# Weights ahead of x's second reading, a later SiLU, and linear attention spread over two steps in a two-layer hybrid decoder

## The chip, the cores and the metric

The kernel runs on the 8 cores of one Trainium2 chip. Each core computes the 128 output rows of its own eighth of the sequence, from all rows before them. The metric is the device time of the slowest core in microseconds, the median over runs. Engines: TensorE (matmul), VectorE, ScalarE, GpSimd, and SyncE, which issues the transfers.

## What is computed

Two layers over `x` of shape (1, 1024, 1024), float32. Layer 0 is the one that the change touches:

```python
hn = rmsnorm(h, norm_w)
proj = hn @ w_in                      # one projection, 3728 columns
gq, gk, gv, g_low, rw, gate = split(proj)
log_decay = log_sigmoid(g_low @ gk_up + gk_bias) / 16
o_a = gla_chunked(gq, gk, gv, log_decay)      # chunked gated linear attention, 4 heads
o_a = o_a * rsqrt(mean(o_a * o_a) + eps) * gla_norm_w
...                                   # RWKV-7: r, k, v, decay, a from rw
o_b = rwkv7_scan(r, decay, k, v, -kk, kk * a)  # S = S diag(w) + (S a^T) b + v^T k, 8 heads
o = concat(o_a, o_b) * silu(gate)
h = h + o @ w_out
```

Layer 1 is sliding-window attention with a gate and an output projection; then a last RMS norm. Only the last 256 rows of layer 0 (the tail) are needed for a core's output, and all rows before them only through the two recurrent states.

## The kernel before

The program is a row of blocks, each with an instruction list per engine in an order written out by hand; engines meet only through semaphores, and an engine's list runs in order. A core lays its rows so that its own 128 are the last of 1024, with zeros in front where there are fewer.

**`project0`** projects 30 weight tiles of 128 columns in the order `W0_ORDER`. The positions that matter here: 17 is the low-rank input, 18 and 19 the queries, 20 and 21 the keys of linear attention (over all 1024 rows), 22 to 25 its four gates and 26 to 29 its four values (both over the 256 rows of the tail only). Every tile is multiplied in a split form (a rounded high part and the rest, three products). For each position SyncE asks for the weights into one of two landing places (`landing`), ScalarE rounds them (`cast`, into `WH`), VectorE makes the low part (`low`, into `WL`), TensorE multiplies (`tile`), ScalarE copies the result out (`keep`, or `gate` with a SiLU). SyncE asks for position n only when the low part of n - 2 is made (`low_part(sp, n - 2)`). TensorE starts a tile only when the one two before it is kept.

VectorE's queue in this stretch is mostly the inversion of small triangular blocks (`invert`); the log decays, the scaling of queries and keys (`scale_gla`), the suffix products and the eight `low` calls are put between its rounds by a table (`between`, `lows_after`). The scaling needs both exponentials of ScalarE (`g_exp`).

The linear attention of the 768 rows before the tail is needed only as a state. It is formed from x itself: `x` is read a second time, in 6 blocks of 512 KB, into `XF`, over the place of the high part of the normed input (`HNH`), whose first 768 columns are free when tile 21 is done; the values' weights go into `WF` (four transfers). `far_sums(i)` multiplies block i with the decayed keys, `far_state` finishes the state.

**`run_chunks`** is the recurrence over 16 chunks of 64 rows, in steps c from -1 to 16. In each step every engine walks the same list of stages (`stages`), each with its own chunk number. TensorE's chain for a step is `u` (L1364), ScalarE's `keep_u` (L1576), TensorE's `state` (L1364), VectorE's `state` sum (L1507), then the next `u`. VectorE's `decay` (L1499) prepares the next sum. Every odd step also turns v (L1396), every step turns the decayed keys (L1403), which GpSimd makes (L962).

Between these lie the four tail chunks of linear attention: `turn_gla` (L1432) and `attend_gla` (L1417, L1422), kept by ScalarE (L1571) and VectorE (`keep_attention`, L1515); `products_gla` (L1441 to L1446) and `keep_gla`; the norm (`root_gla` on ScalarE L1611 and L1614, `norm_gla` on VectorE L1530 and L1532); `turn_gla_output` (L1454) and `gate_gla` (L1539). Before, chunk j has its turns in step 2 + j, its products in 3 + j, norm, turn and gate in 4 + j (the last chunk's turn and gate one step later). `r_products` (L1464) come in steps 6, 8, 10 and 11, kept by VectorE (L1545), and the outputs (`output`, L1388) in steps 13 to 16. `project_gla` (L1476) multiplies the gated linear attention with half of the output weights, three results of four matmuls of 512 columns, in steps 12, 13 and 14, into banks 4, 5 and 7; a fourth result is made in the next block.

Of the kernel before, what the change touches and what calls it, by code (L numbers as in the profile page):

```python
# [46 lines left out]
HEAD_SCALE = 0.125  # L47
Q_TILES = 8
NEG = -1.0e30
OUT_BANKS = (4, 5, 7, 0)  # L50
GATE_BANKS = (2, 3)
EARLY_GATES = 2
V_BANKS = (6, 7)
# [195 lines left out]
def project0(nc, sem, chain, PS, psum, x, XR, HNH, HNL, WR, WH, WL, RAW, gk_sb, scanm, A0, RT, BK, VT, QK, GV, SG, G, GG, XB, small, ident,  # L249
# [91 lines left out]
    with nc.Block() as block:  # L341
        @block.sync
        def _(sp):
            for t in range(TT):
                sp.dma_start(XR[:, t, :], x[:, t, :]).then_inc(row_in[t], 16)
                if t == 0:
                    for dst, src in const_loads:
                        sp.dma_start(dst[:], src).then_inc(const_in, 16)
                if t == 1:
                    for n in range(2):  # L350
                        sp.dma_start(landing(n), w0t[W0_ORDER[n]]).then_inc(w_in[n], 16)
            sp.dma_start(wup_sb, wup).then_inc(low_in, 16)
            for at_rows in glow_rows:
                sp.dma_start(gk_sb[at_rows], gkup).then_inc(low_in, 16)
            sp.dma_start(scanm[:], scan_d).then_inc(scan_in, 16)
            for n in range(2, W0_TILES):
                low_part(sp, n - 2)
                if n == at[W0_GLOW]:
                    sp.wait_ge(low_done, PAIRS)
                if n == at[W0_GLOW] + 2:  # L360
                    sp.wait_ge(mixed, 3 * PAIRS)
                sp.dma_start(landing(n), w0t[W0_ORDER[n]]).then_inc(w_in[n % 2], 16)
                t = n - at[W0_GLA + 3] - 3
                if t >= 0:
                    if t == 0:
                        sp.wait_ge(tile_done, at[W0_GLA + 3] + 1)
                    sp.dma_start(XF[:, :, t * P:(t + 1) * P], x[:, t, :].rearrange("p (k c) -> p k c", k=KT)).then_inc(x_in[t // 3], 16)
            for h in range(4):
                sp.dma_start(WF[:, :, h * P:(h + 1) * P], w0t[W0_GLA + 4 + h]).then_inc(wv_in, 16)
            sp.wait_ge(gz_done, GP)  # L370
            for dst, src in late_tables:
                sp.dma_start(dst, src).then_inc(late_in, 16)
# [22 lines left out]
        def _(pe):  # L395
# [151 lines left out]

            def far_sums(i):

                if i % 3 == 0:  # L550
                    pe.wait_ge(x_in[i // 3], 48)
                if i:
                    pe.wait_ge(gs_kept, i + 1)
                for k in ((6, 7, *range(6)) if i == 0 else range(KT)):
                    if i == 0 and k != 7:
                        pe.wait_ge(gs_kept, {6: 1, 0: 2, 1: 2, 2: 4, 3: 4, 4: 6, 5: 6}[k])
                    last = pe.matmul(PS[4 + k // 2][:, k % 2 * KEYS:(k % 2 + 1) * KEYS], XF[:, k, i * P:(i + 1) * P], far_keys[i],  # L557
                                     start=(i == 0 and k % 2 == 0), stop=(i == FAR - 1 and k % 2 == 1))
                    if i == FAR - 1 and k % 2:
                        last.then_inc(gs_prod, 1)  # L560
# [23 lines left out]
        def _(act):  # L584
# [25 lines left out]
            def cast(n):  # L610

                if CAST_HERE <= n < W0_TILES:
                    act.wait_ge(w_in[n % 2], 16 * (n // 2 + 1))
                    act.wait_ge(tile_done, n - 2)
                    act.activation(WH[:, n % 3], landing(n), ACT.Copy).then_inc(w_high, 1)

            def keep(n, dst, func, base=0, **kw):

                act.wait_ge(tile_done, n + 1)
                for bank, (c0, width) in zip(tile_bank[n % 2], spans(W0_ORDER[n])):  # L620
                    ins = act.activation(dst[:, c0 - base:c0 - base + width], bank[:, 0:width], func, **kw)  # L621
                ins.then_inc(tile_kept, 1)
# [12 lines left out]
            def gate(j):  # L635
                keep(at[W0_GATE + j], SG[:, j, :], ACT.Silu, base=T0)
# [81 lines left out]
                act.activation(l, l, ACT.Ln, bias=1.0).then_inc(gz_step, 1)  # L718
            keep(at[W0_GLA + 2], QK[:, 1, 0, :], ACT.Copy)
            cast(at[W0_GLA + 2] + 3)  # L720
            keep(at[W0_GLA + 3], QK[:, 1, 1, :], ACT.Copy)
            cast(at[W0_GLA + 3] + 3)
            for j in range(GP):
                z, l = (nrm, cum)[j], (e2, sw)[j]
                act.wait_ge(g_rel, j + 1)
                act.activation(l, z, ACT.Exp, scale=-1.0 / NORMALIZER)
                act.activation(GG[:, j, :], GG[:, j, :], ACT.Exp, scale=1.0 / NORMALIZER)
                act.activation(z, z, ACT.Exp, scale=1.0 / NORMALIZER).then_inc(g_exp, 1)
            for j in range(4):
                gate(j)  # L730
                cast(at[W0_GATE + j] + 3)
            act.wait_ge(g_scaled, 4)
            for j in range(4):
                keep(at[W0_GLA + 4 + j], GV[:, j, :], ACT.Copy)
                cast(at[W0_GLA + 4 + j] + 3)
                if j == 2:
                    act.wait_ge(gs_prod, 1)
                    for i in range(FAR):
                        act.activation(far_keys[i], PS[4 + i // 2][:, i % 2 * KEYS:(i % 2 + 1) * KEYS], ACT.Copy,
                                       scale=rs[:, i:i + 1]).then_inc(gs_kept, 1)  # L740
            for k in range(KT):
                if k % 2 == 0:
                    act.wait_ge(gs_prod, 2 + k // 2)
                act.activation(sums[k], PS[4 + k // 2][:, k % 2 * KEYS:(k % 2 + 1) * KEYS], ACT.Copy,
                               scale=col("norm0", k)).then_inc(gs_kept, 1)
# [492 lines left out]
def run_chunks(nc, sb, sem, chain, ctx, PS, A0, RT, BK, VT, QK, GV, G, GG, WS, small, ident, upward, tables_in, SG, KBG, GS, gla_norm,  # L1238
# [16 lines left out]
    R_STEPS = [TILES + i for i in (0, 2, 4, 5)]  # L1255
    STAGE_STEPS = [r - 2 for r in R_STEPS[:-1]] + [R_STEPS[-1] - 1]
    LAST = TAILS - 1
    GLA_AT = 2
    half_rows = (slice(0, C), slice(C, P))

    def buf(name, shape, dt=F):
# [28 lines left out]
    def after(eng, name, n):  # L1290

        if n > 0:
            eng.wait_ge(s[name], n)

    def stages(those):

        for stage, i, n in those:
            if 0 <= i < n:
                stage(i)

    def r_of(c):

        return R_STEPS.index(c) if c in R_STEPS else -1
# [20 lines left out]
    with nc.Block() as block:  # L1324
# [35 lines left out]
        def _(pe):  # L1360
# [106 lines left out]

            def project_gla(i):

                t, h = divmod(i, 2)  # L1470
                if i == 0:
                    pe.wait_ge(loads_in, 16 + 16 * len(loads))
                    after(pe, "ar_kept", TAILS)
                    after(pe, "g_gated", TAILS)
                for k in range(KT // 2):
                    pe.matmul(PS[OUT_BANKS[i]][:], SG[:, k, t * P:(t + 1) * P], W[:, k, h * HB:(h + 1) * HB],  # L1476
                              start=(k == 0), stop=False)

            for c in STEPS:
                g, r = c - GLA_AT, r_of(c)  # L1480
                stages(((u, c, NC), (output, c - 1 - NP, TAILS), (turn_v, (c + 1) // 2 if c % 2 else -1, NC // 2),
                        (turn_kb, c + 1, NC - 1),
                        (turn_gla_output, LAST if g - 3 == LAST else -1, TAILS),
                        (turn_gla, g, TAILS), (r_products, r if r == 2 else -1, TAILS), (state, c, NC - 1),
                        (products_gla, g - 1, TAILS), (turn_gla_output, g - 2, LAST), (r_products, r if r != 2 else -1, TAILS),
                        (attend_gla, g, TAILS),
                        (project_gla, c - NP, 2 * NT - 1)))

        @block.vector
        def _(dve):  # L1490
# [67 lines left out]
            ins.then_inc(s["zero_state"], 1)  # L1558
            dve.wait_ge(s["zero_state"], 1)
            for c in STEPS:  # L1560
                g, r = c - GLA_AT, r_of(c)
                stages(((gate_gla, LAST if g - 3 == LAST else -1, TAILS), (norm_gla, g - 2, LAST), (state, c, NC - 1),
                        (norm_gla, LAST if g - 2 == LAST else -1, TAILS),
                        (decay, c + 1, NC - 1),
                        (keep_r_products, r if r > 1 else -1, TAILS), (gate_gla, g - 2, LAST), (keep_gla, g - 1, TAILS),
                        (keep_output, c - 1 - NP, TAILS),                         (keep_attention, g, TAILS), (keep_r_products, r if r < 2 else -1, TAILS)))

        @block.scalar
        def _(act):
            def keep(dst, src, done):  # L1570
                act.activation(dst, src, ACT.Copy).then_inc(s[done], 1)  # L1571
# [43 lines left out]

            after(act, "zero_state", 1)
            for c in STEPS:
                g = c - GLA_AT
                stages(((keep_u, c, NC), (root_gla, g - 2, LAST), (keep_v, c + 1, NC), (keep_kb, c + 1, NC - 1),
                        (root_gla, LAST if g - 2 == LAST else -1, TAILS),  # L1620
                        (keep_gla_turn, g, TAILS), (stage_r, STAGE_STEPS.index(c) if c in STAGE_STEPS else -1, TAILS)))


# [646 lines left out]
```

## Time and profile before

| what | us |
|---|---|
| median of 3 runs | 531.5 (530.94 to 531.82) |
| the profiled execution: its time | 532.87 |
| its span, first to last instruction, slowest core (5) | 531.1 |
| spans of the eight cores | 524.4 to 531.1 |
| TensorE busy | 471.9 (89%) |
| VectorE busy | 344.9 (65%) |
| ScalarE busy | 275.8 (52%) |
| read from memory | 47.73 MB, 91 GB/s over the span |

The span and what lies around it, 1.8 us, make the profiled execution's time. All trace rows are of core 5, in microseconds from the start of the span. The stretches that the change touches are the end of `project0` (about 205 to 277) and `run_chunks` (345 to 423). A busy share is an average over stages with different limits; what a stage waits for is read from its own rows. A timeline row gives the start, the duration, the engine, the line, what is written and read, how many instructions were merged, and in brackets the engine's idle time before it and what ended that. A row of stretches gives the stretch, its length, the busy time of PE, PEld, DVE, ACT and POOL, the granted clock of TensorE as a share of full speed (0.50 is 1.2 GHz, 1.00 is 2.4 GHz), the DMA share and GB/s. A row of a transfer ends with the microseconds from its request to its landing.

### The profile page before, as it was taken

How to read it: one execution, taken by the hardware profiler on the slowest of the kernel's cores; microseconds unless marked ns; L12 is line 12 of the kernel's file. 1: busy time of each engine (PE TensorE's matmuls, PEld its weight loads, DVE VectorE, ACT ScalarE, POOL GpSimd, SP SyncE). 2: the span in 40 equal slices, each digit the busy share in tenths (PEclk: the TensorE clock that was granted, in tenths of full speed). 3: DMA queues.
4: the chain of work that ended last, by engine and by line, in shares of the span. 5: the costliest groups of instructions: out<-in, count | busy, mean ns of one | idle time of the engine just before them, and what ended most of it. 6: DMA issues, size and time to landing. Idle time of an engine off the chain costs nothing. (4 is left out here: it accounts for less than half of the span.)

```text
span 531.1 us, 12211 instructions; the slowest of 8 cores (524.4 to 531.1 us)
## 1 busy us (share of the span) xinstructions
PE 471.9 (89%) x5128; PEld 393.2 (74%) x5128; DVE 344.9 (65%) x680; ACT 275.8 (52%) x502; POOL 97.6 (18%) x104
## 2 busy tenths in 40 slices
PE   0989989799999999978998999778869998999995
PEld 0779667588787688978878889667756554898983
DVE  2764648893856699987965656447875276484472
ACT  3855966956858437453034555456775333123332
POOL 2301000000001430000013000065574000814501
PEclk9999999989999999989997989969999999999999
DMA  8901122121212321389300000080000096577301
GB/s 217 322 6 33 48 79 79 41 80 40 80 40 80 85 76 39 87 238 237 84 3 4 4 4 4 2 317 4 3 1 2 1 309 246 158 226 254 118 1 41
DMA packets 21831, 49.05 MB, mean 92 GB/s; under 512 B 2096, under 2 KB 13456, under 8 KB 21264
## 3 DMA queue, kind: packets, MB, share of 16 engines
q1 hardware_dynamic: 21776, 48.26, 29.6%
q8 instruction: 41, 0.67, 0.5%
q14 instruction: 14, 0.11, 0.1%
HBM read 47.73 MB, written 0.52 MB: 91 GB/s over the span
## 5 line engine op out<-in xcount | busy, mean ns | idle before, releaser
L242 PE MATMUL ps<-HNH,WH 128*128 128x256 f32 (+2 forms) x208 | 65.0, 335 | 6.5 <-ACT SG L621 3.6
L242 PE MATMUL ps<-HNL,WH 128*128 128x256 f32 (+2 forms) x208 | 63.5, 328 | 0.0
L242 PEld LDWEIGHTS ps<-HNH,WH 128*128 128x128 f32 x208 | 41.0, 197 | 15.0 <-issue 8.1
L962 POOL TENSOR_TENSOR KBG<-BK,G 64x256 f32<-64x256 f32 x60 | 37.4, 643 | 77.5 <-PE ps L1403 76.4
L233 PE MATMUL ps<-HNH,WH 128*128 128x512 f32 (+2 forms) x144 | 49.9, 346 | 0.0
L233 PE MATMUL ps<-HNL,WH 128*128 128x512 f32 (+2 forms) x144 | 48.6, 338 | 0.0
L233 PE MATMUL ps<-HNH,WL 128*128 128x512 f32 (+2 forms) x144 | 48.6, 338 | 0.0
L242 PEld LDWEIGHTS ps<-HNL,WH 128*128 128x128 f32 x208 | 41.2, 198 | 2.8
L245 PE MATMUL ps<-HNH,WL 128*128 128x256 f32 (+2 forms) x208 | 37.4, 323 | 1.0 <-DVE WL L818 1.0
L245 PEld LDWEIGHTS ps<-HNH,WL 128*128 128x128 f32 x208 | 31.5, 194 | 4.2 <-DVE WL L818 1.4
L233 PEld LDWEIGHTS ps<-HNH,WH 128*128 128x128 f32 x144 | 27.7, 192 | 4.6 <-issue 2.0
L630 ACT ACTIVATE RAW<-ps,par 128x512 f32<-128x512 f32 (+1 forms) x22 | 14.2, 648 | 31.0 <-PE ps L233 31.0
L233 PEld LDWEIGHTS ps<-HNL,WH 128*128 128x128 f32 x144 | 27.5, 191 | 2.9
L233 PEld LDWEIGHTS ps<-HNH,WL 128*128 128x128 f32 x144 | 27.6, 192 | 2.6
L1507 DVE TENSOR_TENSOR VSU<-VQ,ps 64x256 f32<-64x256 f32 x30 | 12.5, 417 | 22.3 <-PE ps L1364 22.1
L404 PE MATMUL ps<-ident,BK 128*128 128x128 f32 x64 | 10.8, 317 | 16.2 <-DVE BK L756 15.8
L386 POOL TENSOR_TENSOR WL<-SG,WH 128x1024 fp32r<-128x1024 f32 x1 | 2.4, 2386 | 120.0 <-PE ps L233 120.0
L1576 ACT ACTIVATE VSU<-ps 64x256 f32<-64x256 f32 x32 | 12.1, 379 | 20.5 <-PE ps L1364 19.9
L404 PEld LDWEIGHTS ps<-ident,BK 128*128 128x128 f32 x64 | 8.1, 159 | 18.1 <-issue 12.4
L557 PE MATMUL ps<-VQ,XF 128*128 128x256 f32 x96 | 20.9, 379 | 0.0
L1588 ACT ACTIVATE VSU<-ps 64x512 f32<-64x512 f32 x32 | 18.9, 590 | 3.2 <-PE ps L1396 2.6
L1879 POOL CAST WO1H<-BK 128x1024 fp32r<-128x1024 f32 x8 | 8.5, 1063 | 65.5 <-POOLq L1647 48.1
(314 smaller groups left out, 1166.4 us busy)
## 6 DMA issues: line engine op xcount, KB each, us to landing
WR<-in_w0t SPq DMA_DIRECT2D x15, 512.0 KB, 4.2
GV<-in_w1t SPq DMA_DIRECT2D x10, 512.0 KB, 5.1
BK<-in_x SPq DMA_DIRECT2D x8, 512.0 KB, 11.7
A<-in_w0t SPq DMA_DIRECT2D x8, 512.0 KB, 4.1
WO<-in_wout SPq DMA_DIRECT2D x1, 4096.0 KB, 14.8
BK<-in_wout SPq DMA_DIRECT2D x1, 4096.0 KB, 22.4
W1B<-in_w1t SPq DMA_DIRECT2D x8, 512.0 KB, 5.2
RAW<-in_w0t SPq DMA_DIRECT2D x6, 512.0 KB, 4.8
```

The source lines that it names most:

```text
L233: last = pe.matmul(out, a, b, start=(k == 0 and i == 0), stop=(k == n - 1 and i == 2))
L242: pe.matmul(out, ah, b, start=(k == 0 and i == 0), stop=False)
L245: last = pe.matmul(out, lows(k)[0], highs(k)[1], start=False, stop=(k == n - 1))
L386: ins = pool.tensor_tensor(WL[:, n % 2], landing(n), WH[:, n % 3].bitcast(F), ALU.subtract)
L404: last = pe.transpose(PS[4 + g % 4][:, j * P:(j + 1) * P], XR[:, 2 * i + j, k * P:(k + 1) * P], ident[:])
L557: last = pe.matmul(PS[4 + k // 2][:, k % 2 * KEYS:(k % 2 + 1) * KEYS], XF[:, k, i * P:(i + 1) * P], far_keys[i], start=(i == 0 and k % 2 = ...
L630: act.activation(RAW[:, n % 2, c0 + 1:c0 + 1 + width], bank[:, 0:width], ACT.Copy, scale=mu)
L962: last = pool.tensor_tensor(KBG[d % 2][rows, :, at_half, :], BK[rows, i, :, cols(d)], G[rows, :, d:d + 1].to_broadcast([C, PAIRS, C]), ALU ...
L1507: ins = dve.tensor_tensor(of_parity(VS[(c + 1) % 2][rows], e), SD[rows], by_pair(BANK_S, rows), ALU.add)
L1576: ins = act.activation(of_parity(VU[c % 2][rows], e), by_pair(BANK_U, rows), ACT.Copy)
L1588: ins = act.activation(dst, of_parity(v, e).unsqueeze(1).to_broadcast([C, 2, PAIRS, C]), ACT.Copy)
L1879: pool.tensor_copy(high[:, k, :], raw[:, k, :]).then_inc(wo1_split, 1)
```

## The change

In `project0`: SyncE asks for the weights of all positions first; the six blocks of x follow the last of them (they stood one behind each of positions 24 to 29), with a semaphore for the first two blocks and one for the other four (three and three before). ScalarE's first exponentials go ahead of the keep of tile 21, the second ones behind the keep of the first gate and the rounding of position 25; the four gates are kept as they are, and one SiLU over all four follows when the last tile is kept.

In `run_chunks`: chunk j of linear attention has its turns in step 1 + 2j, its products in 2 + 2j, its norm in 3 + 2j, its turn and gate in 4 + 2j. The three results of the projection are made in two parts each, of two matmuls, one part per step from 10 to 15; the first waits for the gate of the last chunk, the fifth for the last r products; banks are used in another order. The order of the stages inside a step changes with it.

```diff
-OUT_BANKS = (4, 5, 7, 0)
+OUT_BANKS = (7, 5, 4, 0)
...
                 sp.dma_start(landing(n), w0t[W0_ORDER[n]]).then_inc(w_in[n % 2], 16)
-                t = n - at[W0_GLA + 3] - 3
-                if t >= 0:
-                    if t == 0:
-                        sp.wait_ge(tile_done, at[W0_GLA + 3] + 1)
-                    sp.dma_start(XF[:, :, t * P:(t + 1) * P], x[:, t, :].rearrange("p (k c) -> p k c", k=KT)).then_inc(x_in[t // 3], 16)
+            sp.wait_ge(tile_done, at[W0_GLA + 3] + 1)
+            for t in range(FAR):
+                sp.dma_start(XF[:, :, t * P:(t + 1) * P], x[:, t, :].rearrange("p (k c) -> p k c", k=KT)).then_inc(x_in[t > 1], 16)
...
-                if i % 3 == 0:
-                    pe.wait_ge(x_in[i // 3], 48)
+                if i in (0, 2):
+                    pe.wait_ge(x_in[i // 2], (32, 64)[i // 2])
...
-            keep(at[W0_GLA + 3], QK[:, 1, 1, :], ACT.Copy)
-            cast(at[W0_GLA + 3] + 3)
-            for j in range(GP):
+            def exponents(j):
+
                 z, l = (nrm, cum)[j], (e2, sw)[j]
                 act.wait_ge(g_rel, j + 1)
                 act.activation(l, z, ACT.Exp, scale=-1.0 / NORMALIZER)
                 act.activation(GG[:, j, :], GG[:, j, :], ACT.Exp, scale=1.0 / NORMALIZER)
                 act.activation(z, z, ACT.Exp, scale=1.0 / NORMALIZER).then_inc(g_exp, 1)
+
+            exponents(0)
+            keep(at[W0_GLA + 3], QK[:, 1, 1, :], ACT.Copy)
+            cast(at[W0_GLA + 3] + 3)
             for j in range(4):
-                gate(j)
+                keep(at[W0_GATE + j], SG[:, j, :], ACT.Copy, base=T0)
                 cast(at[W0_GATE + j] + 3)
+                if j == 0:
+                    exponents(1)
...
+            act.wait_ge(tile_kept, W0_TILES)
+            act.activation(SG[:, 0:4, :], SG[:, 0:4, :], ACT.Silu)
...
-    GLA_AT = 2
+    GLA_AT = 1
+    PROJECT_AT = 10
...
+    def gla_of(c, later=0):
+
+        n = c - GLA_AT - later
+        return n // 2 if n % 2 == 0 else -1
...
             def project_gla(i):
 
+                i, part = divmod(i, 2)
                 t, h = divmod(i, 2)
-                if i == 0:
+                if i == 0 and part == 0:
                     pe.wait_ge(loads_in, 16 + 16 * len(loads))
+                    after(pe, "g_gated", TAILS)
+                if i == 2:
                     after(pe, "ar_kept", TAILS)
-                    after(pe, "g_gated", TAILS)
-                for k in range(KT // 2):
+                for k in range(part * KT // 4, (part + 1) * KT // 4):
...
-                g, r = c - GLA_AT, r_of(c)
+                g, r = gla_of(c), r_of(c)
                 stages(((u, c, NC), (output, c - 1 - NP, TAILS), (turn_v, (c + 1) // 2 if c % 2 else -1, NC // 2),
                         (turn_kb, c + 1, NC - 1),
-                        (turn_gla_output, LAST if g - 3 == LAST else -1, TAILS),
                         (turn_gla, g, TAILS), (r_products, r if r == 2 else -1, TAILS), (state, c, NC - 1),
-                        (products_gla, g - 1, TAILS), (turn_gla_output, g - 2, LAST), (r_products, r if r != 2 else -1, TAILS),
+                        (products_gla, gla_of(c, 1), TAILS), (turn_gla_output, gla_of(c, 3), TAILS), (r_products, r if r != 2 else -1, TAILS),
                         (attend_gla, g, TAILS),
-                        (project_gla, c - NP, 2 * NT - 1)))
+                        (project_gla, c - PROJECT_AT, 2 * (2 * NT - 1))))
...
-                stages(((gate_gla, LAST if g - 3 == LAST else -1, TAILS), (norm_gla, g - 2, LAST), (state, c, NC - 1),
-                        (norm_gla, LAST if g - 2 == LAST else -1, TAILS),
+                stages(((state, c, NC - 1),
+                        (norm_gla, gla_of(c, 2), TAILS),
                         (decay, c + 1, NC - 1),
-                        (keep_r_products, r if r > 1 else -1, TAILS), (gate_gla, g - 2, LAST), (keep_gla, g - 1, TAILS),
+                        (keep_r_products, r if r > 1 else -1, TAILS), (gate_gla, gla_of(c, 3), TAILS), (keep_gla, gla_of(c, 1), TAILS),
...
-                stages(((keep_u, c, NC), (root_gla, g - 2, LAST), (keep_v, c + 1, NC), (keep_kb, c + 1, NC - 1),
-                        (root_gla, LAST if g - 2 == LAST else -1, TAILS),
+                stages(((keep_u, c, NC), (keep_v, c + 1, NC), (keep_kb, c + 1, NC - 1),
+                        (root_gla, gla_of(c, 2), TAILS),
```

## Rows read from the trace of the kernel before

**Rows 1.** Stretches: engines' busy time, granted clock, DMA share, GB/s

```profile
220.00:252.00 32.00, 26.47 (x207) 25.88 (x206) 26.73 (x69) 18.21 (x29) 0.00 (x0) 0.95 0.88 215
229.60:232.40 2.80, 2.79 (x13) 2.80 (x14) 2.56 (x11) 1.08 (x2) 0.00 (x0) 0.50 0.97 325
```

**Rows 2.** SyncE's timeline: requests for weight positions 25 and 29

```profile
221.91 0.34 SPq L362 DMA_DIRECT2D RAW<-in_w0t  x1
...
241.22 0.33 SPq L362 DMA_DIRECT2D RAW<-in_w0t  x1
```

**Rows 3.** Time to landing: positions 24 (asked 213.10), 25, 29; x (asked 241.59)

```profile
WR<-in_w0t SPq DMA_DIRECT2D x1, 512.0 KB, 4.1
...
RAW<-in_w0t SPq DMA_DIRECT2D x1, 512.0 KB, 7.2
...
RAW<-in_w0t SPq DMA_DIRECT2D x1, 512.0 KB, 6.3
XF<-in_x SPq DMA_DIRECT2D x1, 512.0 KB, 7.7
```

**Rows 4.** Timelines of ScalarE, VectorE and TensorE, end of project0

```profile
226.73 1.04 ACT L728 ACTIVATE GV<-GV 128x1024 f32<-128x1024 f32 x1
...
227.90 0.76 DVE L900 TENSOR_TENSOR VQ<-VQ,GV 128x256 f32<-128x256 f32 x2 [1.68 <-ACT GV L728]
...
229.61 0.55 PE L242 MATMUL ps<-HNH,WH 128*128 128x256 f32 x1 [3.58 <-ACT SG L621]
...
251.98 20.89 PE L557 MATMUL ps<-VQ,XF 128*128 128x256 f32 x96
```

**Rows 5.** TensorE's timeline, steps 3 to 5 of the recurrence (start, duration, ...)

```profile
360.76 0.69 PE L1364 MATMUL ps<-VSU,WS 128*64 128x64 f32 x16 [0.61 <-DVE VSU L1507]
...
362.89 0.63 PE L1364 MATMUL ps<-VSU,KB 128*64 128x64 f32 x16
363.45 0.44 PE L1441 MATMUL ps<-VTOK,GA 64*64 64x128 f32 x4
...
364.81 0.40 PE L1417 MATMUL ps<-VQ 64*64 64x64 f32 x8
...
367.62 0.66 PE L1432 MATMUL ps<-ident,GV 128*64 128x128 f32 x8 [0.97 <-DVE GA L1515]
...
370.13 0.44 PE L1454 MATMUL ps<-ident,KTOK 128*128 128x128 f32 x2
```

**Rows 6.** ScalarE's timeline: last keep of step 3, a square of step 4

```profile
363.37 0.58 ACT L1571 ACTIVATE KB<-ps 128x512 f32<-128x512 f32 x1
...
367.17 0.31 ACT L1611 ACTIVATE KTOK<-KTOK 128x128 f32<-128x128 f32 x1 [0.30 <-DVE GV L1525]
```

**Rows 7.** Single lines of VectorE: ns minimum/median/maximum, first and last start

```profile
L1532 DVE TENSOR_SCALAR KTOK<-KTOK,small x8: 273/464/661, 368.4 to 387.2; 128x128 f32<-128x128 f32 x8
...
L1499 DVE TENSOR_TENSOR VQ<-VSU,G x30: 409/422/920, 346.0 to 411.7; 64x256 f32<-64x256 f32 x30
```

**Rows 8.** TensorE's timeline, steps 10 to 16

```profile
393.63 0.69 PE L1364 MATMUL ps<-VSU,WS 128*64 128x64 f32 x16 [1.23 <-DVE VSU L1507]
...
397.68 0.69 PE L1364 MATMUL ps<-VSU,WS 128*64 128x64 f32 x16 [1.23 <-DVE VSU L1507]
...
399.83 1.10 PE L1464 MATMUL ps<-WS,BK 128*64 128x64 f32 x32
401.23 0.69 PE L1364 MATMUL ps<-VSU,WS 128*64 128x64 f32 x16 [0.29 <-DVE VSU L1507]
...
403.39 3.70 PE L1476 MATMUL ps<-WO,SG 128*128 128x512 f32 x8
...
420.15 2.19 PE L1388 MATMUL ps<-WS,VSU 128*64 128x64 f32 x64
```

**Rows 9.** VectorE's timeline, step 10

```profile
396.57 0.85 DVE L1507 TENSOR_TENSOR VSU<-VQ,ps 64x256 f32<-64x256 f32 x2 [1.72 <-PE ps L1364]
...
398.34 0.69 DVE L1545 TENSOR_TENSOR WS<-ps,upward 128x512 f32<-128x512 f32 x1
```

More of the change, by code:

```diff
@@ L1560, in _ @@
             for c in STEPS:
-                g, r = c - GLA_AT, r_of(c)
-                stages(((gate_gla, LAST if g - 3 == LAST else -1, TAILS), (norm_gla, g - 2, LAST), (state, c, NC - 1),
-                        (norm_gla, LAST if g - 2 == LAST else -1, TAILS),
+                g, r = gla_of(c), r_of(c)
+                stages(((state, c, NC - 1),
+                        (norm_gla, gla_of(c, 2), TAILS),
                         (decay, c + 1, NC - 1),
-                        (keep_r_products, r if r > 1 else -1, TAILS), (gate_gla, g - 2, LAST), (keep_gla, g - 1, TAILS),
+                        (keep_r_products, r if r > 1 else -1, TAILS), (gate_gla, gla_of(c, 3), TAILS), (keep_gla, gla_of(c, 1), TAILS),
                         (keep_output, c - 1 - NP, TAILS),                         (keep_attention, g, TAILS), (keep_r_products, r if r < 2 else -1, TAILS)))
@@ L1617, in _ @@
             for c in STEPS:
-                g = c - GLA_AT
-                stages(((keep_u, c, NC), (root_gla, g - 2, LAST), (keep_v, c + 1, NC), (keep_kb, c + 1, NC - 1),
-                        (root_gla, LAST if g - 2 == LAST else -1, TAILS),
+                g = gla_of(c)
+                stages(((keep_u, c, NC), (keep_v, c + 1, NC), (keep_kb, c + 1, NC - 1),
+                        (root_gla, gla_of(c, 2), TAILS),
                         (keep_gla_turn, g, TAILS), (stage_r, STAGE_STEPS.index(c) if c in STAGE_STEPS else -1, TAILS)))
```

## The prediction

> **What bounds the kernel now.** I read the stretches first, then the queue of SyncE, the time each transfer took to land, and last the timelines of the two stages that the diff touches. The stages are separate blocks, so a stage's gain counts only where it moves that stage's last instruction.
>
> Stage one is the end of `project0`, from 220 to 252 us. TensorE works 26.5 of 32 us there, the DMA engines are 88% busy and the granted clock averages 0.95 [rows 1]. A weight tile is asked for only when VectorE has made the low part of the tile two before it; then it must land, be rounded by ScalarE (`cast`) and split again. This ring, not TensorE, sets the pace: position 29, the last, is asked for at 241.22 [rows 2]. The longest hole of TensorE, 3.58 us, ends at 229.61, when ScalarE at last keeps the first gate, behind all six exponentials and the SiLU's table [rows 4]. The stage's end is `far_sums`, 20.9 us from 251.98 without a gap, then `far_state`; nothing in the change shortens those.
>
> Stage two is `run_chunks`. A step is u, keep u, state product, state sum, next u. An odd step without other work takes 401.23 - 397.68 = 3.55 us, and TensorE idles 1.23 us before such a u [rows 8]. Two things lengthen steps: linear attention, all four parts of which fall on each of steps 4 and 5, and projection, whose row of four matmuls stands in front of the next u.
>
> **Stage one, worked out.** Undisturbed weights land in 4.1 us; position 25, queued behind a block of x, took 7.2, and position 29, with a block of x in front of it, 6.3 [rows 3]. With x behind all weights, position 25 lands at 221.91 + 4.1 = 226.0 instead of 229.1. That is 3 us better, but look who waits: the new queue of ScalarE is keep gate 0, cast 25, then `exponents(1)`. So the last exponential (two of 1.04 us and a small one, 2.1 together [rows 4]) ends at 226.0 + 1.1 + 2.1 = 229.2, where it ended 226.73 + 1.04 = 227.8. VectorE's scaling, which started at 227.90 after a wait of 1.68, starts at 229.35, 1.45 later. Behind it in VectorE's queue stand the low parts of 25, 26 and 27, which release the requests for 27, 28 and 29. Position 29 is therefore asked for at 241.22 + 1.45 = 242.7, and lands 4.1 later, at 246.8, if nothing disturbs it; before, it landed 6.3 after its request, at 247.5. The early gain is spent in one queue and paid back by a faster landing: 0.7 us at most.
>
> Bounds for its landing: 4.1 and 6.3, hence 246.8 to 249.0; nothing stands in front of it any more, so I take 247.2. The trace shows x slowing a weight that it stands ahead of; whether x behind a weight slows it can't be read here. The Trainium skill's page "DMA: Bandwidth & Descriptors", section "Queues, rings and completion order", says that each DMA engine takes a queue's descriptors in ring order; by that the weight keeps 4.1 and the stage gains about 0.3.
>
> After landing come a cast (1024 columns, 1.04 as in [rows 4]) and a keep of 256 columns, about 0.4; the last tile could start at 248.4 to 250.6, and not before the turns of the far keys are over, near 248.7; it was about 249.0. From 247.2 it is 248.8, 0.2 sooner, which I count as no change. The moved SiLU is one pass over 1024 columns plus one table load, about 2.4 us, after tile 29 on a ScalarE that has nothing to do until the far sums end; cost 0, and 2.4 if that cover were gone. `exponents(0)` moves ahead of tile 21's keep into ScalarE's idle time, cost 0. The late tables move behind x and WF in SyncE's queue, to about 265 or 270; their first reader is in the next block, behind the far sums. TensorE's clock fell to 0.50 for 2.8 us after the 3.58 hole [rows 1, 4]; the new holes are shorter, about 1 to 2 us each, so I expect none of it, a gain that the ring hides.
>
> Now x itself, 512 KB a block. It is the first thing that `far_sums` waits for, and it is asked for 20 us later. Before, the last x landed at 241.59 + 7.7 = 249.3, 1.8 after position 29 [rows 3]; at the 215 GB/s of the whole stage a block takes 2.44 [rows 1]. From 247.2 the second block lands at 250.8 to 252.1, just in time for 252; the sixth, six blocks after the weight, at 258.0 to 261.8. It is needed two sixths into the far sums, at 251.98 + 6.95 = 258.9. So 0 to 2.9 us of stall; 1.8 is the spacing of two transfers in a full queue, as here, so I take 0. Sum of stage one: 0, bounds -0.3 and +2.9.
>
> **Linear attention over two steps.** Steps 3 to 9 took 393.63 - 360.76 = 32.9 us [rows 5, 8]. Work now splits so: odd steps 1 to 7 hold the turns and the attention matrix of chunk j and the norm of chunk j-1; even steps hold the products of j and turn and gate of j-1.
>
> An odd step: u to state product takes 2.13 [rows 5], 0.5 more than without the eight transposes, and the rest of the loop is unchanged: 3.55 + 0.5 = 4.0. The attention product lies in the wait for the state sum.
>
> An even step: products wait until VectorE has kept the attention matrix (such a wait cost 0.97 us at 367.62 [rows 5]). In the odd step ScalarE finishes its keeps at 363.95 - 360.76 = 3.2 and then squares and roots (two squares of 0.31 with their read-outs and a root, about 1.0), to 4.2 [rows 6]. Then VectorE normalises, decays, and keeps the matrix (0.3). Normalising is two instructions of 0.27 to 0.66 and a reciprocal of 0.17, decaying two of 0.41 to 0.92 [rows 7]: 0.7 to 1.5 and 0.8 to 1.8. The long ends lie beside GpSimd's work; here GpSimd's decayed keys are done before the norm starts, so I take 0.85 and 0.9. The matrix is kept at 4.2 + 0.85 + 0.9 + 0.3 = 6.25, that is 2.25 into the even step. Products take 364.81 - 363.45 = 1.36 and the two transposes 0.4 [rows 5], and the next u can go at 4.05. Steps 6 and 8 have the products with r behind them, 1.0 more: 5.05.
>
> Steps 3 to 9 come to 3 x 4.0 + 3.55 + 4.05 + 2 x 5.05 = 29.7, against 32.9: -3.2. Step 1 now has the eight transposes at half clock, up to 1.0; I take +0.75. Sum: -2.4. With the short ends the products follow the state product at once and even steps are 3.85 and 4.85: -3.5 with step 1 at 0.3. With the long ends the matrix is kept 1.55 later, even steps are 5.6 and 6.6: +2.2.
>
> **Projection in six parts.** Half the old row is 3.70 / 2 = 1.85 us [rows 8]. Steps 12, 13 and 14 had four matmuls after the state product; the next u was free 1.9 after that product starts, the matmuls end 0.6 + 3.7 after it: about 2.3 lost each. With two matmuls, 0.55 is lost: -1.8 each, -5.4 for three. But three new steps get a part.
>
> Step 10 is where the diff hurts. The first part waits for the gate of the last chunk (`g_gated`), and that gate is made in step 10 too. In VectorE's queue the sum of the state (start 396.57), the decay and the r products (0.69 from 398.34) come first, and only at 399.03 would the gate of 0.48 run [rows 9]: 399.5, that is 5.9 after the step's start at 393.63. TensorE stands at that wait, and behind it in its queue stands u of step 11, ready at 397.68. It goes at 399.6 + 1.85 = 401.4: +3.7.
>
> Step 11 has turns of v, and r products from 399.83 for 1.0; then 1.85 of projection. Its next u, at 401.23 before, would go at 402.7: +1.5. In step 15 the last part stands between two output products which ran back to back (2.19 from 420.15 [rows 8]): +1.8, nothing covers it. Sum: 3.7 + 1.5 + 1.8 - 5.4 = +1.6; bounds +1.0 (the gate half a microsecond sooner) and +3.0 (the clock, below). New bank order: every bank is free by its first part, cost 0.
>
> **Sum.** 0 - 2.4 + 1.6 = -0.8. On the profiled execution's 532.87 that is 532.1; its time lies 1.4 above the median of the runs shown, so the forecast is 531.5 - 0.8 = 530.7. Its own range, half a microsecond on each of the two larger terms, is 529.8 to 531.7.
>
> **Rivals.**
> (a) The hidden loss, on the other side: x comes late. At 2.44 us a block `far_sums` stalls 2.9 before its third block: -0.8 + 2.9 = +2.1, 533.6. It decides from a spacing of 2.27 up, where the stall of 1.9 makes the whole a loss over 1.06. For it: six blocks and four of WF now stand in one unbroken queue, and the DMA engines were 88% busy. Against: the one spacing read from a full queue, 1.8.
> (b) VectorE's queue in even steps stays as long as the far ends of [rows 7]: +2.2 + 1.6, so 535.3; half way, -0.1 + 1.6 or 533.0. For it: those durations occur in these same steps now. Against: GpSimd's work ends earlier in the step.
> (c) The clock falls in step 10, after TensorE has stood 2.8 us. The nearest rows: after 3.58 us of standing it was granted 0.50, 1.2 GHz, for 2.8 us [rows 1, 4], which lost 1.4: 530.7 + 1.4 = 532.1. The Trainium skill says the same in "TensorE: Matmul & The Clock Gate", "What's actually happening": throttled is the default and activity releases it. Against: the hole is shorter than the one that did it.
> (d) Faster: the short ends hold and the far sums gain their 0.3, -3.5 + 1.6 - 0.3 = -2.2: 529.3. For it: the decay took 0.42 an instruction at the median.
>
> **How the numbers follow.** Forecast 0.48 (of which 0.20 below -1.06), (a) 0.11, (b) 0.11 (at its half way), (c) 0.14, (d) 0.16. What a measurement can tell is about 0.2%, 1.06 us. Faster: 0.20 + 0.16 = 0.36. Slower: (a) and (b), 0.22. Within: 0.28 + 0.14 = 0.42. The range takes in (d), (c) and half of (b), and is cut just below (a): 529.0 to 533.5.
>
> **What would show it.** In the trace after: position 25 landing in 4.1 us but VectorE's scaling starting near 229.35; the last request near 242.7; `far_sums` starting within 0.5 of 251.98 and, if I am right, no gap before its third block. In the recurrence, odd steps of 4.0, even ones near 4.05, and step 10 near 7.7 us with TensorE idle before the first projection, released by the gate. I am wrong if even steps run past 5, if `far_sums` shows a wait on x, or if step 10 is shorter than 6.

## The result, and the profile after

| what | us |
|---|---|
| before, median of 11 runs on the same chip | 532.94 (530.94 to 535.57) |
| after, median of 11 runs | 535.48 (533.52 to 537.64) |
| ratio after to before | 1.0052, interval 1.0028 to 1.0076 |
| the profiled execution of after: its time; its longest span (core 4) | 537.64; 535.3 |

The change costs some 2.5 us, where -0.8 was forecast. Some executions of a kernel run slower on one half of the chip; every ratio and every mean span below leaves them out. Three terms made that sum, so three stretches were measured in both traces, each as the mean over the eight cores:

| stretch | before | after | difference | forecast |
|---|---|---|---|---|
| end of tile 21 to end of the far sums | 52.01 | 54.34 | +2.3 | 0 |
| u of step 1 to u of step 10 | 40.92 | 37.97 | -2.95 | -2.4 |
| u of step 10 to the first product of the next block | 30.44 | 34.48 | +4.0 | +1.6 |

Their sum is 3.4 us, inside the interval of the ratio (1.5 to 4.0 us). The middle term held within 0.55. The first and the last were sized wrongly.

**Stage one.** Core 4 of after, requests on SyncE (answers to [rows 2]): position 25, position 29, and x behind it in one row.

```profile
223.14 0.33 SPq L362 DMA_DIRECT2D RAW<-in_w0t  x1
...
244.22 0.33 SPq L362 DMA_DIRECT2D RAW<-in_w0t  x1
244.59 12.78 SPq L365 DMA_DIRECT2D XF<-in_x  x6
```

Timelines of ScalarE, VectorE and TensorE of the same core (answers to [rows 4]):

```profile
227.72 1.06 ACT L613 ACTIVATE WH<-RAW 128x1024 fp32r<-128x1024 f32 x1 [2.91 <-DMA RAW<-in_w0t]
...
229.74 1.04 ACT L725 ACTIVATE GV<-GV 128x1024 f32<-128x1024 f32 x1
...
230.91 0.76 DVE L905 TENSOR_TENSOR VQ<-VQ,GV 128x256 f32<-128x256 f32 x2 [3.47 <-ACT GV L725]
...
231.19 0.36 PE L242 MATMUL ps<-HNH,WH 128*128 128x256 f32 x1 [1.05 <-ACT SG L619]
...
256.04 22.67 PE L555 MATMUL ps<-VQ,XF 128*128 128x256 f32 x96 [2.46 <-DMA XF<-in_x]
```

Read it as the prediction walked it. ScalarE stands at the rounding of position 25 until its weights land, so its second exponentials end at 230.78, and VectorE's scaling waits for them. That wait is 2.79 to 3.76 us on the eight cores, 3.16 in the mean, where it was 1.68 [rows 4]: 1.5 us later, as worked out. TensorE's hole shrinks from 3.58 us to 1.05. The ring pays: measured from the end of tile 21, position 29 is asked for after 22.40 us in the mean, 20.95 before. Then the transfers bill once more: the last row is the far sums' start, held 2.46 us by x. On other cores the wait comes inside the far sums. TensorE of core 0, whose far sums were one row without a gap before (20.89 us, as in [rows 4]):

```profile
250.33 7.07 PE L555 MATMUL ps<-VQ,XF 128*128 128x256 f32 x32
259.70 14.08 PE L555 MATMUL ps<-VQ,XF 128*128 128x256 f32 x64 [2.30 <-DMA XF<-in_x]
```

Six of eight cores stand there for 0.68 to 2.58 us, in front of the third block, which waits for all of the other four. Transfers of core 0, with the time to landing (answers to [rows 3]): position 29 (asked for at 241.45), the first block of x (241.82), the last (249.06 or later; landed at 259.7, when the wait above ends).

```profile
RAW<-in_w0t SPq DMA_DIRECT2D x1, 512.0 KB, 4.0
XF<-in_x SPq DMA_DIRECT2D x1, 512.0 KB, 5.4
...
XF<-in_x SPq DMA_DIRECT2D x1, 512.0 KB, 10.6
```

The weight lands at 245.45 and the first block at 247.2: 1.8 us behind it, just the spacing of [rows 3]. The other five blocks take 12.5 us, 2.5 each. Core 0 is the slowest here: by the same rows of all eight cores the five take 2.0 to 2.5 us each, 2.2 in the mean. And 1.8 is no fixed gap: the first block comes 1.7 to 2.8 us behind the weight on the eight cores, and in the trace of before the block behind position 29 came 1.6 to 4.1 us behind it. Stretches of core 0, from the first far sum to the third block (columns as in [rows 1]):

```profile
250.33:257.40 7.07, 7.07 (x34) 5.89 (x32) 6.67 (x15) 2.72 (x3) 0.00 (x0) 1.00 0.91 219
257.40:259.70 2.30, 0.00 (x1) 0.00 (x1) 2.15 (x7) 0.00 (x0) 0.00 (x0) 1.00 0.83 218
```

At 219 GB/s a block of 524 KB takes 2.4 us; [rows 1] had nearly the same rate, 215 GB/s. On core 4 the clock fell after the wait. A stretch of that core, after its 2.46 us of waiting:

```profile
256.00:264.00 8.00, 7.96 (x29) 6.73 (x30) 7.52 (x18) 0.37 (x1) 0.00 (x0) 0.79 0.89 243
```

TensorE is busy all the time there, at a mean clock of 0.79, and the far sums take 22.67 us instead of 20.89. The other seven cores, with waits of up to 2.58 us, kept the full clock there.

**The recurrence.** TensorE of core 4, steps 3 and 4, and from step 10 on (answers to [rows 5] and [rows 8]; L1375 is u and state product, L1452 the products of linear attention, L1489 the projection):

```profile
364.46 0.69 PE L1375 MATMUL ps<-VSU,WS 128*64 128x64 f32 x16
...
368.48 0.69 PE L1375 MATMUL ps<-VSU,WS 128*64 128x64 f32 x16 [0.64 <-DVE VSU L1519]
...
370.02 0.69 PE L1375 MATMUL ps<-VSU,KB 128*64 128x64 f32 x16 [0.27 <-ACT VSU L1588]
370.64 0.44 PE L1452 MATMUL ps<-VTOK,GA 64*64 64x128 f32 x4
...
372.46 0.69 PE L1375 MATMUL ps<-VSU,WS 128*64 128x64 f32 x16
...
393.85 0.69 PE L1375 MATMUL ps<-VSU,WS 128*64 128x64 f32 x16 [1.23 <-DVE VSU L1519]
...
400.06 3.11 PE L1489 MATMUL ps<-WO,SG 128*128 128x512 f32 x4 [3.03 <-DVE SG L1551]
403.10 1.12 PE L1375 MATMUL ps<-VSU,WS 128*64 128x64 f32 x16
...
406.73 1.98 PE L1489 MATMUL ps<-WO,SG 128*128 128x512 f32 x4
408.64 0.69 PE L1375 MATMUL ps<-VSU,WS 128*64 128x64 f32 x16
```

Steps 3 and 4 take 368.48 - 364.46 = 4.02 and 3.98, and in step 4 the products follow the state product without a wait. Step 10 takes 9.25. TensorE stands 3.03 us in front of the first part, and when it goes, part and u take 3.11 and 1.12 where the same rows take 1.98 and 0.69 a step later. VectorE of the same core (answers to [rows 9]) shows why it stands: sum, decay and r products go ahead of the gate, as in the prediction.

```profile
396.79 0.85 DVE L1519 TENSOR_TENSOR VSU<-VQ,ps 64x256 f32<-64x256 f32 x2 [0.44 <-PE ps L1375]
397.68 1.12 DVE L1511 TENSOR_TENSOR VQ<-VSU,G 64x256 f32<-64x256 f32 x2
398.83 0.69 DVE L1557 TENSOR_TENSOR WS<-ps,upward 128x512 f32<-128x512 f32 x1
399.44 0.47 DVE L1551 SCALAR_TENSOR_TENSOR SG<-ps,par,SG 128x256 f32<-128x256 f32 x1
```

One core of eight, core 7, stands just as long and keeps its clock; its step 10 takes 8.10 us:

```profile
392.69 1.95 PE L1489 MATMUL ps<-WO,SG 128*128 128x512 f32 x4 [3.03 <-DVE SG L1551]
```

### The profile page after: what moved, and what is told of

Same layout as the page of the kernel before. It is cut to its first block and busy times, and to the rows that moved or that the text cites. A ratio compares the mean times of both kernels' runs of the same rounds, so it can differ in the third digit from the quotient of the medians.

```text
span 535.0 us, 12212 instructions; the slowest of 8 cores (526.2 to 535.3 us)
## 1 busy us (share of the span) xinstructions
PE 475.1 (89%) x5128; PEld 392.8 (73%) x5128; DVE 342.2 (64%) x680; ACT 276.0 (52%) x503; POOL 98.4 (18%) x104
## 5 line engine op out<-in xcount | busy, mean ns | idle before, releaser
L555 PEld LDWEIGHTS ps<-VQ,XF 128*128 128x128 f32 x96 | 18.1, 190 | 4.1 <-DMA XF<-in_x 1.8
```

## The experiments

The time is that of the slowest core, and whether a core runs a stretch at half clock varies: step 1 of the changed kernel took 3.99 to 4.07 us on four cores at full clock, and 5.30 to 6.18 on the other four at a mean clock of 0.50 to 0.73. So beside the ratio stands a second measure: the mean of the eight cores' spans over the same runs (5 to 9 of each kernel, 13 or 14 of before), minus that of before; its standard error is 0.3 to 0.5 us.

| kernel | ratio to before | interval | mean span, us |
|---|---|---|---|
| e1, the new front alone | 1.0041 | 1.0005 to 1.0077 | +2.4 |
| e2, the new recurrence alone | 0.9999 | 0.9972 to 1.0027 | +0.8 |
| e3, e2 with two gates for the first part | 0.9905 | 0.9879 to 0.9931 | -4.0 |
| e4, e2 with the wait filled | 0.9976 | 0.9951 to 1.0001 | -1.2 |
| e5, e1 with two blocks of x earlier | 1.0046 | 1.0007 to 1.0084 | +1.8 |
| e6, e1 with the old ScalarE | 1.0036 | 0.9993 to 1.0078 | +1.1 |
| e7, e3 from step 9 on | 0.9896 | 0.9843 to 0.9949 | -5.2 |
| e8, e7 with a third front | 0.9896 | 0.9847 to 0.9945 | -6.8 |
| e9, the changed kernel with two gates | 0.9982 | 0.9945 to 1.0019 | -1.3 |
| e10, the front of e8 alone | 0.9994 | 0.9958 to 1.0031 | -1.1 |

The fronts by their traces, from the end of tile 21, mean of the eight cores, in us. The front of before is in five of the profiled kernels (before, e2, e3, e4, e7), whose far sums end after 51.2 to 52.4: so far is one execution to be trusted, and their mean is the one to compare with.

| front | position 29 asked for | far sums start | take | end |
|---|---|---|---|---|
| before, five kernels | 20.95 | 30.81 | 20.89 | 51.70 |
| after | 22.40 | 31.79 | 22.55 | 54.34 |
| e1 | 22.31 | 31.38 | 22.30 | 53.68 |
| e5 | 22.31 | 31.88 | 20.89 | 52.77 |
| e6 | 20.94 | 30.29 | 22.07 | 52.36 |
| e10 | 19.30 | 29.23 | 20.89 | 50.12 |

**e1 and e2: each half alone.** e1 has the diff of `project0` and the recurrence of before; e2 the diff of `run_chunks` and the front of before.

> Only the first block's part of the change (weights first, x behind them, the exponentials and the SiLU moved); the recurrence as before. Theory L (x comes late): the far sums wait for x at their start and before their third block, their end lies about 2.3 us later than before, counted from the end of tile 21, mean over the cores; time +1.5 to +3 us against the kernel before. Rival N (the first block is neutral, as forecast, and the recurrence holds the whole loss): 0, within 1 us, no wait on x.

> Only the recurrence's part of the change. Theory L with a gain of 3 us in steps 1 to 9 and a loss of 4 in steps 10 to 16: about +1 us against before. Rival N: the whole loss of the change, +2.7 us.

The losses are two and separate. The front alone costs 0.41%, and its far sums wait for x as in the changed kernel. The recurrence alone loses little: its steps 1 to 9 take 36.97 us where step 1 runs at full clock (39.94 before), and from step 10 on it takes 34.5 (30.44 before), so -2.97 and +4.1 leave about +1. The mean span shows +0.8; the ratio, 0.9999, does not show it.

**e3 and e4: what the wait in step 10 costs.** The first result of the projection uses the first half of the tail's rows, and so only the first two gates. e3:

```diff
                 if i == 0 and part == 0:
                     pe.wait_ge(loads_in, 16 + 16 * len(loads))
+                    after(pe, "g_gated", TAILS // 2)
+                if i == 1 and part == 0:
                     after(pe, "g_gated", TAILS)
```

e4 keeps the wait for all four gates and fills it with three matmuls (six in the trace's count, as the two of a part are four there) whose result the first part overwrites:

```diff
+                    after(pe, "g_gated", TAILS // 2)
+                    for k in range(3):
+                        pe.matmul(PS[OUT_BANKS[i]][:], SG[:, k, 0:P], W[:, k, 0:HB], start=True, stop=True)
                     after(pe, "g_gated", TAILS)
```

> The recurrence's part alone, but the first projection waits for two gates instead of four (its rows are those of the first two chunks), and the third part waits for all four. Theory W (TensorE's standing at the wait for the last gate is what makes step 10 long): step 10 falls from 9.6 to about 5.0 us, no half clock behind it, steps 10 to 16 end at or below 30.4 us; time about -3.5 us against before. Rival P (six parts cost what they cost, the wait is only where the time shows): step 10 above 7 or the time not below before.

> The recurrence's part alone, the wait for all four gates kept, but three matmuls of 512 columns whose result is overwritten fill TensorE's standing time (extra work that changes nothing in the result). Theory C (of the 4 us lost in steps 10 to 16, about 2 are the clock that falls because TensorE stands): step 10 at 7.7 to 8.0 us at full clock, step 11 at 5.1, time 2 us below the recurrence's part alone. Rival Q (the queue behind the wait is all of it, the clock is not): step 10 stays at 9 or more, or grows by the filling.

TensorE of e4, core 1: the filling, the rest of the wait, the part at full clock, the next u.

```profile
388.77 2.74 PE L1482 MATMUL ps<-WO,SG 128*128 128x512 f32 x6
391.87 1.98 PE L1487 MATMUL ps<-WO,SG 128*128 128x512 f32 x4 [0.36 <-DVE SG L1549]
393.79 0.69 PE L1370 MATMUL ps<-VSU,WS 128*64 128x64 f32 x16
```

TensorE of e3, core 3: step 10 without the wait.

```profile
389.52 0.69 PE L1370 MATMUL ps<-VSU,WS 128*64 128x64 f32 x16 [1.22 <-DVE VSU L1516]
...
392.55 1.88 PE L1486 MATMUL ps<-WO,SG 128*128 128x512 f32 x4
394.36 0.69 PE L1370 MATMUL ps<-VSU,WS 128*64 128x64 f32 x16
```

Step 10 takes 9.6 to 9.8 us on all cores of e2, 393.79 - 385.75 = 8.04 on all of e4, 4.84 on all of e3. From its u to the next block it is 34.5, 32.86 and 29.65 us. So 1.7 us of the loss is clock, given back by useless work, and 3.2 us is the queue behind the wait. In the mean span e4 stands 2.0 us below e2; the intervals of their two ratios overlap.

**e5 and e6: which part of the front.** e5 is e1 with x divided:

```diff
+                t = n - (W0_TILES - 3)
+                if 0 <= t < 2:
+                    if t == 0:
+                        sp.wait_ge(tile_done, at[W0_GLA + 3] + 1)
+                    sp.dma_start(XF[:, :, t * P:(t + 1) * P], ...).then_inc(x_in[0], 16)
+            for t in range(2, FAR):
+                sp.dma_start(XF[:, :, t * P:(t + 1) * P], ...).then_inc(x_in[1], 16)
```

e6 is e1 with ScalarE's list of before (all six exponentials behind tile 21, a SiLU per gate).

> The front of the changed kernel with the recurrence of before, but block 0 of x asked for behind the weights of position 27, block 1 behind 28, the other four behind 29. Theory (x comes late): far_sums finds its first blocks landed and the later four run ahead of it, so the far sums take 20.8 to 21.5 us without a wait on x inside, and the front ends about 2 us earlier than with all of x last (e1, +2.2); position 29 lands up to 1 us later for the x in front of it. In all +0.5 us against before, between -0.2 and +1.2: ratio 0.9995 to 1.0025. Rival (the ring of weights and not x holds the loss): the far sums start as late as in e1 and the time stays at +2: ratio 1.004.

> SyncE's order of the changed kernel (all weights first, x behind them), but ScalarE's order and SiLU as before the change; recurrence of before. Theory (the second exponentials behind the rounding of position 25 delay VectorE's scaling and so the last request): without that order position 29 is asked for about 1.5 us earlier than in e1, x comes as much earlier, and the far sums end about 0.9 us later than before the change: ratio 1.0015. Rival (ScalarE's order is irrelevant, x in an unbroken queue costs everything): +2.2 us as e1, ratio 1.004.

TensorE of e5, core 0, and of e6, core 0:

```profile
251.55 20.89 PE L559 MATMUL ps<-VQ,XF 128*128 128x256 f32 x96
```

```profile
250.04 7.07 PE L555 MATMUL ps<-VQ,XF 128*128 128x256 f32 x32
258.00 14.08 PE L555 MATMUL ps<-VQ,XF 128*128 128x256 f32 x64 [0.89 <-DMA XF<-in_x]
```

By the traces e6 does what theory said, and e5 half of it. With two blocks ahead of the last two weights no core of e5 waits for x (20.89 us on all). But the far sums start as late as in e1, even 0.5 us later, which is what the rival said; they end 0.9 us earlier than in e1, where about 2 was expected, and 1.1 us after those of the old front. With ScalarE's old order position 29 is asked for 1.4 us earlier than in e1 and the far sums end 1.3 us earlier, though they still wait. So 1.4 us of the ring's delay comes from ScalarE's queue and 1.4 us of waiting from x; the two overlap. The times don't settle it: the ratios of both (1.0046, 1.0036) lie near the 1.004 of their rivals, e5's above what was expected, and neither interval is apart from that of e1. In the mean span e5 stands 0.7 and e6 1.3 below e1, against far sums that end 0.9 and 1.3 earlier; with errors of some 0.5 this agrees, and shows no more.

**e7 to e10: what follows.** e7 is e3 with `PROJECT_AT = 9`. e8 adds the changed front with e5's order of x and this order on ScalarE:

```diff
             cast(at[W0_GLA + 3] + 3)
+            exponents(1)
             for j in range(4):
                 keep(at[W0_GATE + j], SG[:, j, :], ACT.Copy, base=T0)
                 cast(at[W0_GATE + j] + 3)
-                if j == 0:
-                    exponents(1)
```

e9 is the changed kernel with e3's edit alone; e10 is e8's front with the recurrence of before.

> The front of before; the recurrence of the changed kernel with the first parts of the projection waiting for two gates of four only, and the six parts one step earlier, in steps 9 to 14. Theory (a part costs a step only what it stands past the next u; between the last outputs nothing covers it): step 9 goes from 3.5 to about 4.1 us, step 15 loses its part and 1.9 us: about 1.3 us less than with the parts in steps 10 to 15 (e3, ratio 0.9905), 6.2 us less than before: ratio 0.988. Rival (step 9 stands at the gates of the second chunk, or step 10 is no shorter without the first part): no gain over e3, ratio 0.990 to 0.992.

> The recurrence of e7 with the front of the changed kernel, in which ScalarE's second exponentials stand ahead of the keep of the first gate, directly behind the rounding of position 24, and blocks 0 and 1 of x are asked for behind the weights of positions 27 and 28. Theory (ScalarE's queue held VectorE's scaling and so the ring): VectorE's scaling finds its exponentials ready, position 29 is asked for about 2 to 3 us earlier than in the changed kernel, and the far sums end 0 to 1.5 us earlier than with the front of before: ratio 0.985 to 0.988. Rival (the transfers of x are the limit whatever the ring does): far sums end 1 to 2 us later than with the front of before, ratio 0.990 to 0.992.

> The changed kernel with one edit: the first parts of the projection wait for two gates of four, the third for all. Theory (the two losses are separate and add): the front stays 2.2 us dearer than before, the recurrence gains 5.1 us as in e3; step 10 takes 4.8 us instead of 9.7; in all about 2.9 us less than before: ratio 0.9945. Rival (the later front shifts waits of the recurrence, so that they don't add): step 10 or the steps after it differ from e3 and the ratio is 0.998 or more.

> The front of e8 (all weights first, ScalarE's second exponentials directly behind the rounding of position 24, two blocks of x behind positions 27 and 28, one late SiLU) with the recurrence of before. Theory (the far sums set what follows, so their earlier end reaches the end of the kernel): far sums end 2.3 us earlier after tile 21 than before, ratio 0.9955, between 0.993 and 0.998. Rival (a stage behind the far sums waits for something that did not move, and takes it back): far sums 2.3 us earlier, but the stretch from there to the recurrence that much longer, ratio 0.999 to 1.001.

e7: step 9 takes 4.12 us instead of 3.50, step 10 still 4.84, and from step 10's u to the next block it is 27.74 instead of 29.65; 1.3 us in the trace, as expected. The ratio, 0.9896, lies nearer the rival's 0.990 than the 0.988 that was expected, and that of e3 (0.9905) is not apart from it. VectorE and TensorE of e8, core 6: the scaling without a wait, and the far sums in one row.

```profile
226.27 0.76 DVE L908 TENSOR_TENSOR VQ<-VQ,GV 128x256 f32<-128x256 f32 x2
...
250.42 20.89 PE L559 MATMUL ps<-VQ,XF 128*128 128x256 f32 x96
```

In e8 and e10 position 29 is asked for 1.6 us earlier than with the old front and 3.1 earlier than in the changed kernel. The far sums end 2.1 (e8) and 1.6 us (e10) earlier than with the old front, more than was expected of e8 and less than of e10. The stretch from there to the recurrence is 71.5 us in e10, 71.4 before, and 70.7 to 71.5 in the five kernels with the old front, whose mean is 71.1; so against that mean the trace shows 0.4 us of the gain taken back at most. But e10's ratio, 0.9994, shows no gain outside its interval and lies where its rival said; its mean span falls by 1.1. e8's ratio, 0.9896, missed its range of 0.985 to 0.988 and equals e7's, while its mean span is 1.6 lower. e8 beats both kernels: 525.53 us in the median against 530.74 for before on the same chip.

e9 came out at 0.9982, where 0.9945 was expected and the rival began at 0.998. The rival's reason is not seen: the recurrence is e3's to 0.01 us in every step from 10 to 14. The front is dearer than that of after (far sums 23.2 us in the profiled execution). There x came 2.98 and 3.72 us late on cores 3 and 0, and their 64 matmuls then took 15.75 and 15.77 us instead of 14.08. In the mean span it comes to -1.3, and e1 and e3 add up to 2.4 - 4.0 = -1.6; within the error of 0.5 the front's loss and the wait's add.

## Why the prediction was wrong, step by step

- **Stage one, "so I take 0": wrong by 2.3 us** (2.6 against the mean of the five kernels with the old front). The main step that failed is the spacing of x, "1.8 is the spacing of two transfers in a full queue". It was the gap of one pair, a weight and the block behind it, on one core; in the same trace of before that pair lies 1.6 to 4.1 us apart. After the change the six blocks follow the weight at 2.2 us a block in the mean of the cores (2.0 to 2.4). That is above the 1.95 at which the sum begins to stall (258.9 less 247.2, shared by six), and just below the 2.27 of rival (a), which only cores 0, 2 and 4 pass; (a)'s rate gave 2.44 and a stall of 2.9, with a chance of 0.11. The 2.3 us are, in the mean of the cores: 1.4 from waits inside the far sums (0.68 to 2.58 us on six cores) and starting again after them, 0.3 from core 4's wait at their start, 0.2 from that core's half clock, and 0.4 from the ring.
- **The ring of weights: the delay right, the payback too large.** The scaling was to start 1.45 us later and the last request with it: 1.5 us more waiting, the request 1.45 later. The last weight was to land faster by 1.8 us (4.5 for 6.3) and took 4.4; but core 5's 6.3 [rows 3] was not the mean of before, which is 5.5 (3.9 to 6.9). So 1.1 came back and 0.4 stayed. On core 4 weights without x in front of them landed in 3.4 to 4.8 us, against 4.1, and 6.3 and 7.2 with it [rows 3]. What could not be read beforehand shows now: x behind a weight slows it too, but less. Position 29, with six blocks right behind it, took 3.9 to 4.9 us, the two weights before it 3.2 to 3.8. The Trainium skill's "DMA: Bandwidth & Descriptors", section "Queues, rings and completion order", has each DMA engine consume a queue's descriptors in ring order; the trace agrees in so far as x in front costs more than x behind.
- **TensorE's clock after the holes, "I expect none of it": wrong on core 4.** Its hole was the wait for x.
- **Linear attention, -2.4: near, 0.55 too careful.** Steps 3 to 9 came to 29.4 us (29.7 worked out), the odd ones to 4.01 and 3.94, the even to 3.98 and 4.97 (4.05 and 5.05); step 1 cost 0.64 more (0.75) and step 2 came out 0.12 shorter. One wait of the working did not happen: the attention matrix was to be kept 2.25 us into the even step and to hold the products; on core 4 it is kept at 370.39, 1.91 into step 4, and the products follow at once. VectorE's queue of even steps took the short ends; rival (b) did not happen.
- **The projection, +1.6: the queue behind the gate right, the clock missed, the size wrong by 2.4.** Worked out against measured (mean of the cores): step 10 +3.7 against +5.3, step 11 +1.5 against +1.8, steps 12 to 14 -5.4 against -5.05, the last part +1.8 against +1.9. On core 7, whose clock held, step 10 took 8.10 and the whole is +2.5: so 0.9 us are small errors of the parts, and 1.5 us, the rest, is the clock (1.7 by e4). That was rival (c), priced at 1.4 with a chance of 0.14. "The hole is shorter than the one that did it" was the argument against, and it failed: after a wait of 3.03 us the clock fell on seven cores of eight, and in e2 on all eight. The Trainium skill's "TensorE: Matmul & The Clock Gate", section "What's actually happening", calls the throttled state the default and activity what lifts it; the filled wait of e4, whose clock stayed at full speed on all cores, agrees.
- **The rivals together.** (a) and (c) were held as alternatives, each alone. They sit in different stages, and x came late and the clock fell in one and the same kernel: 2.9 + 1.4 on top of -0.8 gives +3.5, and the stretches show +3.4. That the two agree so well is luck: (a) is 0.6 too dear for its stage and linear attention 0.55, and the projection misses 1.0 the other way.

Left open: why the changed order takes 2.2 us a block where the stretches of cores 0 and 4 show the DMA engines 83 to 91% busy (a block in larger pieces wasn't tried), and why the mean spans of e1, e5, e6 and e10 all lie 0.5 to 0.7 us above what their far sums give against the old front's (their stretch from there to the recurrence is 0.0 to 0.6 us longer than the mean of the five, which themselves lie 0.8 apart).

## What to carry to other kernels

The gap of one pair of transfers on one core is no rate. Price a row of them at the bytes per second of a stretch whose queue was full, from the first to the last block: that gave 2.44 us a block where 2.2 was measured, the pair gave 1.8. Take a value between such bounds and not the kind end, and let the reader's first blocks go into the holes that a ring of weights leaves. In an in-order queue a wait should ask for the least that its instruction reads: asking for four gates where two were read cost 3.2 us of queue and 1.7 of clock, and turned a gain of 1% (e3) into none (e2). Rivals in separate stages add up; give their sum a chance as well.

## What the runs showed of the hardware

- A wait of 3.03 us of TensorE was followed by half clock on seven of eight cores and by full clock on one, in the same execution and at the same place; in e2 it was followed by half clock on all eight.
- Three useless matmuls of 512 columns in that wait kept the full clock on all cores: step 10 took 8.04 us instead of 9.6 to 9.8.
- Six blocks of 512 KB in one queue, on eight cores at once, came 2.0 to 2.5 us apart in the mean of a core, 2.2 over the eight; core 0, the slowest, moved 219 GB/s.
- A weight of 512 KB landed in 3.2 to 3.8 us with nothing beside it in the queue (positions 27 and 28), in 3.9 to 4.9 with six blocks right behind it (position 29), and before in 6.1 to 7.3 with a block of x asked for 1.6 us ahead of it (position 25).
